# A 65-column stationary operand for the router logits with the narrow turns grouped, and a final output turned to token rows and scaled out of PSUM

## What was changed

The router's weights and biases become one flat buffer, and each logits matmul loads 65 columns of it instead of 36, so that 29 further output rows of PSUM bank 7 are written that nobody reads. The transposes of the 32 sample tokens, whose stationary operand has 32 columns, are no longer made at every k, but four at a time at k = 3 and k = 7. At the end, each final tile is transposed into three 128-token windows (the third overlaps the second) in six PSUM banks as it becomes ready; the sums of squares are taken per token with three small matmuls, the last tile's straight from its squares; the root and reciprocal are 128x3; ScalarE and VectorE each scale three 512-column halves on the way out of PSUM, and three transfers write token rows. GpSimd has no part in it any more. The root's table is asked for after the last sigmoid, ahead of the last square. The output changes its layout from (P, KD, T) to (T, D).

```diff
--- before.py
+++ after.py
@@ -24,6 +24,7 @@
 FF, FT = 3072, 24
 LAG, OUT_K = 7, 17
 G, EPG, NE, FH = 4, 8, 32, 256
+LW = 65
 WIN = 64
 PAIRS = NE // 2
 PASSES = -(-T // WIN)
@@ -72,7 +73,7 @@
 
 H_STAGE = {"ffn0": 0, "ple0": 1, "mix1": 2, "ffn1": 3, "ple1": 4, "fin": 5}
 LAYER = {"ffn0": 0, "ple0": 0, "mix1": 0, "ffn1": 1, "ple1": 1, "fin": 1}
-H_RSTD = {"ple0": 0, "mix1": 1, "ple1": 2, "fin": 3}
+H_RSTD = {"ple0": 0, "mix1": 1, "ple1": 2}
 PLE_BANK = (4, 5, 6, 0)
 ADD_BANK = (3, 7, 2)
 QL_BANK = (6, 7, 4, 5)
@@ -141,8 +142,9 @@
     hn_t = sb("hn", [P, KD, T])
     const = sb("const", [P, N_CONST])
     par = sb("par", [P, N_PAR])
-    w_r = sb("w_r", [P, 2, KD, G + NE])
-    b_r = sb("b_r", [P, 2, G + NE])
+    w_b = sb("w_r", [P, 2 * (KD + 1) * (G + NE)])
+    w_r = w_b[:, 0:2 * KD * (G + NE)].rearrange("p (l k n) -> p l k n", l=2, k=KD)
+    b_r = w_b[:, 2 * KD * (G + NE):].rearrange("p (l n) -> p l n", l=2)
     eps = sb("eps", [P, 3])
     pT = sb("std_rstd", [P, 2, T])
     std_t, rstd_t = pT[:, 0, :], pT[:, 1, :]
@@ -276,6 +278,7 @@
     y_none = sg.rearrange("p b t -> p (b t)")[:, 0:D]
     side_slot = [big[:, 2 * SLOT:3 * SLOT], big[:, 3 * SLOT:4 * SLOT], big[:, 4 * SLOT:5 * SLOT],
                  hn_t[:, :, :].rearrange("p k t -> p (k t)")[:, 0:SLOT], big[:, 0:SLOT], big[:, SLOT:2 * SLOT]]
+    y_tok = big[:, 0:3 * D].rearrange("p (t n) -> p t n", t=3)
     y12 = big[:, 0:6 * D].rearrange("p (k t n) -> p k t n", k=2, t=3)
     class Routing:
 
@@ -468,9 +471,10 @@
                 sp.wait_ge(sem("y12_in1"), 32)
                 sp.wait_ge(sem("y12_in2"), 32)
             load_slot(s)
-        for k in range(1, KD, 2):
-            sp.wait_ge(sem("y_p"), k // 2 + 1)
-            sp.dma_start(io["y_out"][:, k, :], hn_t[:, k, :]).then_inc(sem("out"), 16)
+        for t, (t0, tn) in enumerate(TOK):
+            sp.wait_ge(sem("y_a"), t + 1)
+            sp.wait_ge(sem("y_d"), t + 1)
+            sp.dma_start(io["y_out"][t0:t0 + tn, :], y_tok[P - tn:P, t, :]).then_inc(sem("out"), 16)
 
 
     @block.gpsimd
@@ -610,10 +614,6 @@
             load_keys(pool, chunk)
         moe0()
         moe1()
-        pool.wait_ge(sem("h_rstd"), 4)
-        for k in range(1, KD, 2):
-            pool.wait_ge(sem("h_gain"), 8 * H_STAGE["fin"] + k + 1)
-            pool.tensor_tensor(hn_t[:, k, :], hn_t[:, k, :], rstd_t[:, :], ALU.mult).then_inc(sem("y_p"), 1)
 
 
     @block.scalar
@@ -668,8 +668,8 @@
         act.wait_ge(sem("ckt_ps"), 1)
         nc.scalar.activation(ckt[:, 0:2, :].rearrange("p t c -> p (t c)"), bank(6), ACT.Copy).then_inc(sem("ckt"), 1)
         nc.scalar.activation(ckt[0:NS_, 2, :], ps[0:NS_, 7, 0:KV], ACT.Copy).then_inc(sem("ckt"), 1)
-        act.dma_start(w_r[:, :, :, :], io["w_r"]).then_inc(sem("wr_in"), 16)
-        act.dma_start(b_r[:, :, :], io["b_r"]).then_inc(sem("wr_in"), 16)
+        act.dma_start(w_r, io["w_r"]).then_inc(sem("wr_in"), 16)
+        act.dma_start(b_r, io["b_r"]).then_inc(sem("wr_in"), 16)
 
         def take_ql(h0, h1):
             for h in range(h0, h1):
@@ -872,8 +872,11 @@
                 nc.scalar.activation(SG[L][:, m % 4, :], SG[L][:, m % 4, :], ACT.Sigmoid).then_inc(sem("pg_sig"), 1)
                 if m >= 1:
                     square_h(NEXT[L], m - 1)
+            if L == 1:
+                nc.scalar.activation(eps[:, 2:3], eps[:, 0:1], ACT.Sqrt)
             square_h(NEXT[L], KD - 1)
-            root_h(NEXT[L])
+            if L == 0:
+                root_h(NEXT[L])
 
         act.wait_ge(sem("out"), 48)
         route_rows(0, q_hn, (q_std, q_rstd), q_lgs)
@@ -898,10 +901,13 @@
         experts1()
         ple_part(1)
 
-        for k in range(0, KD, 2):
-            act.wait_ge(sem("y_d"), k // 2 + 1)
-            act.dma_start(io["y_out"][:, k, :], hn_t[:, k, :]).then_inc(sem("out"), 16)
-        act.wait_ge(sem("out"), 16 * (4 + KD))
+        act.wait_ge(sem("h_ss"), H_STAGE["fin"] + 1)
+        nc.scalar.activation(tok_std, ps[:, 7, 0:3], ACT.Sqrt, bias=eps[:, 0:1], scale=1.0 / D).then_inc(sem("h_std"), 1)
+        act.wait_ge(sem("tok_r"), 3)
+        for t, (t0, tn) in enumerate(TOK):
+            nc.scalar.activation(y_tok[P - tn:P, t, 0:512], ps[P - tn:P, 1 + t, :], ACT.Copy,
+                                 scale=tok_rstd[P - tn:P, t:t + 1]).then_inc(sem("y_a"), 1)
+        act.wait_ge(sem("out"), 16 * (4 + 3))
 
 
     @block.vector
@@ -1462,8 +1468,9 @@
                 add_h(m, sg[:, m % 4, :])
                 dve.wait_ge(sem("h_upd"), 8 * H_STAGE[nxt] + m + 1)
                 gain(nxt, m, hn_t, g_nxt)
-            sum_sq(nxt, KD - 1)
-            rstd(nxt)
+            if L == 0:
+                sum_sq(nxt, KD - 1)
+                rstd(nxt)
 
         experts0()
         ple_part(0)
@@ -1553,8 +1560,12 @@
         dve.wait_ge(sem("out"), 64)
         experts1()
         ple_part(1)
-        for k in range(0, KD, 2):
-            nc.vector.tensor_tensor(hn_t[:, k, :], hn_t[:, k, :], rstd_t[:, :], ALU.mult).then_inc(sem("y_d"), 1)
+        dve.wait_ge(sem("h_std"), H_STAGE["fin"] + 1)
+        nc.vector.reciprocal(tok_rstd, tok_std).then_inc(sem("tok_r"), 1)
+        dve.wait_ge(sem("tok_r"), 3)
+        for t, (t0, tn) in enumerate(TOK):
+            nc.vector.tensor_scalar(y_tok[P - tn:P, t, 512:1024], ps[P - tn:P, 4 + t, :], tok_rstd[P - tn:P, t:t + 1], None, ALU.mult
+                                    ).then_inc(sem("y_d"), 1)
 
 
     @block.tensor
@@ -1775,7 +1786,8 @@
 
             pe.wait_ge(sem("scales"), 2)
             pe.wait_ge(sem("h_upd"), 8 * H_STAGE[f"ffn{L}"] + k + 1)
-            last = mm(ps[0:G + NE, 7, 0:T], w_r[:, L, k, :], h_t[:, k, :], start=(k == 0), stop=(k == KD - 1))
+            at = (L * KD + k) * (G + NE)
+            last = mm(ps[0:LW, 7, 0:T], w_b[:, at:at + LW], h_t[:, k, :], start=(k == 0), stop=(k == KD - 1))
             if k == KD - 1:
                 last.then_inc(sem("lg_ps"), 1)
             else:
@@ -1785,9 +1797,11 @@
             pe.wait_ge(sem("h_gain"), 8 * H_STAGE[f"ffn{L}"] + k + 1)
             if k == 4:
                 pe.wait_ge(sem("hr_a"), 6 * L + 3)
-            for t, (t0, tn) in enumerate(TOK):
-                last = nc.tensor.transpose(ps[0:tn, 4 + t, (k % 4) * P:(k % 4) * P + P], hn_t[:, k, t0:t0 + tn], ident)
+            for t in range(2):
+                nc.tensor.transpose(ps[:, 4 + t, (k % 4) * P:(k % 4) * P + P], hn_t[:, k, P * t:P * t + P], ident)
             if k % 4 == 3:
+                for j in range(k - 3, k + 1):
+                    last = nc.tensor.transpose(ps[0:NS_, 6, (j % 4) * P:(j % 4) * P + P], hn_t[:, j, NP_:T], ident)
                 last.then_inc(sem("hr_ps"), 1)
 
         for m in range(KD):
@@ -2336,7 +2350,26 @@
                 logits(1, m - 2)
                 turn_rows(1, m - 2)
         experts1()
-        sum_norm("fin")
+
+        def turn_out(k):
+
+            pe.wait_ge(sem("h_gain"), 8 * H_STAGE["fin"] + k + 1)
+            for t, w0 in enumerate((0, P, T - P)):
+                nc.tensor.transpose(ps[:, 1 + 3 * (k // 4) + t, (k % 4) * P:(k % 4) * P + P], hn_t[:, k, w0:w0 + P], ident)
+
+        for k in range(KD - 1):
+            if k == 4:
+                pe.wait_ge(sem("pg_z"), 8 + KD - 1)
+            turn_out(k)
+        pe.wait_ge(sem("h_std"), H_STAGE["fin"])
+        pe.wait_ge(sem("h_sum"), 8 * H_STAGE["fin"] + KD - 1)
+        for t, w0 in enumerate((0, P, T - P)):
+            mm(ps[:, 7, t:t + 1], SQ_SUM[1][:, w0:w0 + P], ones[:, 0:1], start=(t == 0), stop=False)
+        turn_out(KD - 1)
+        pe.wait_ge(sem("h_sq"), 8 * H_STAGE["fin"] + KD)
+        for t, w0 in enumerate((0, P, T - P)):
+            last = mm(ps[:, 7, t:t + 1], SQ_IN[1][:, (KD - 1) % 2, w0:w0 + P], ones[:, 0:1], start=False, stop=(t == 2))
+        last.then_inc(sem("h_ss"), 1)
 
 
 
@@ -2480,7 +2513,7 @@
     arrays = {k: np.ascontiguousarray(v) for k, v in arrays.items()}
     nc = bacc.Bacc("TRN2", target_bir_lowering=False, num_devices=1)
     io = {k: nc.dram_tensor(k, v.shape, mybir.dt.from_np(v.dtype), kind="ExternalInput").ap() for k, v in arrays.items()}
-    outs = {"y_out": (P, KD, T), "ckv_out": (P, 2, T), "kr_out": (RO, T), "vs_out": (P, FT, NS_)}
+    outs = {"y_out": (T, D), "ckv_out": (P, 2, T), "kr_out": (RO, T), "vs_out": (P, FT, NS_)}
     for k, shape in outs.items():
         io[k] = nc.dram_tensor(k, shape, FP, kind="ExternalOutput").ap()
     io["hn_rows"] = [nc.dram_tensor(f"hn_rows{L}", (T, D), FP).ap() for L in range(2)]
@@ -2489,7 +2522,7 @@
     build(nc, io)
     got = run_bass_kernel_spmd(nc, [arrays], core_ids=[0]).results[0]
     rows = lambda a: a.transpose(2, 1, 0).reshape(a.shape[2], -1)
-    y, c, v = rows(got["y_out"]), rows(got["ckv_out"]), rows(got["vs_out"])
+    y, c, v = np.asarray(got["y_out"]), rows(got["ckv_out"]), rows(got["vs_out"])
     r = got["kr_out"].T
     new = (1, DEC_B, DEC_S, -1)
     return (y[:NP_].reshape(1, NP_, D), y[NP_:].reshape(DEC_B, DEC_S, D),
```

## The computation

```python
for i in range(DEPTH):                                # 2 layers
    h = h + mixer[i](rmsnorm(h, g_mix[i]))
    h = h + hier_moe(rmsnorm(h, g_ffn[i]))
    h = h + sigmoid(rmsnorm(h, g_ple[i]) @ w_gate[i]) * (p[i] @ w_proj[i])
y = rmsnorm(h, g_final)                               # h * rsqrt(mean(h*h) + 1e-6) * g

# hier_moe(t): router of 4 groups x 8 experts, best group, top 2 of its 8 experts
pg = softmax(t @ w_rg + b_rg)                         # (288, 4)
le = t @ w_re + b_re                                  # (288, 32)
a = silu(t @ w_gate[e]) * (t @ w_up[e]) * gates       # 32 experts, hidden 256
out = sum over e of a @ w_down[e]
```

## Where the time went without the edit

| what | value |
|---|---|
| measured, median of 3 | 1042.32 us |
| profiled execution, its own time | 1045.94 us |
| its span | 1044.0 us |
| TensorE matmuls, busy | 970.9 us (93% of the span) |
| VectorE, ScalarE, GpSimd busy | 371.1, 177.8, 85.9 us |
| HBM traffic | 300.26 MB, mean 288 GB/s |
| 148 to 172 us: TensorE busy, DMA share | 24.00 of 24.00 us, 1.01 |
| 172 to 190 us: TensorE busy, DMA share | 17.63 of 18.00 us, 0.39 |
| 716 to 735 us: TensorE busy, DMA share | 19.00 of 19.00 us, 0.38 |
| weight load of 36, of 128 columns (median ns) | 111, 190 |
| y_out transfers: number, size, issue to landing | 8, 144 KB, 1.8 us |
| VectorE, 128x512 out of PSUM, line 1481 | 697 ns |
| 1.18 MB in y_out transfers, last bytes moved near | 1038.4 us |

### Its profile

One profiled execution on the slowest core, in us unless ns is written; L12 is line 12 of the kernel. 1 busy time (PEld: TensorE's weight loads), 2 busy tenths in 40 slices (PEclk: granted clock), 3 DMA queues, 4 the chain that ended last, 5 costly groups with the idle time before them and its releaser, 6 DMA issues.

```text
span 1044.0 us, 13565 instructions
## 1 busy us (share of the span) xinstructions
PE 970.9 (93%) x5271; PEld 592.6 (57%) x5271; DVE 371.1 (36%) x993; ACT 177.8 (17%) x370; POOL 85.9 (8%) x129
## 2 busy tenths in 40 slices
PE   6989999999989889999999999999999999978893
PEld 5766576565545355644468887777644444422472
DVE  4565323733332225521134554310542222211255
ACT  2122214111112003210021110001311111111221
POOL 2444000000000000000000000000111111110101
PEclk9999999999999989999999999999999999999997
DMA  9958798599999998803453332436599999999701
GB/s 359 370 158 271 268 421 346 237 421 421 421 418 421 420 421 358 344 8 154 161 215 123 124 123 104 152 119 247 203 386 419 417 419 416 420 419 421 296 35 46
DMA packets 56101, 300.26 MB, mean 288 GB/s; under 512 B 10178, under 2 KB 17538, under 8 KB 24034
## 3 DMA queue, kind: packets, MB, share of 16 engines
q1 hardware_dynamic: 44640, 277.18, 65.9%
q0 software_dynamic: 9376, 18.63, 5.5%
q10 hardware_dynamic: 2018, 3.53, 1.0%
HBM read 299.86 MB, written 11.51 MB: 298 GB/s over the span
## 4 chain that ended last, share of the span: by engine, by line
PE 69%; DMA 14%; issue 7%; DVE 4%; POOLq 3%; POOL 1%; ACT 1%; SPq 0%; ACTq 0%; DVEq 0%
DMA ring_sb<-stream 10%; PE ps L2268 9%; PE ps L2311 9%; PE ps L2124 8%; PE ps L2238 8%; PE ps L2133 4%; PE ps L1815 3%; PE ps L1799 3%; DMA scr_sb<-stream 3%; PE ps L1893 3%; PE ps L1884 3%; PE ps L1918 2%; POOLq L605 2%; PE ps L1926 2%; PE ps L2083 1%
## 5 line engine op out<-in xcount | busy, mean ns | idle before, releaser
L2268 PE MATMUL ps<-hn_sb,ring_sb 128*128 128x288 f32 x384 | 96.3, 407 | 0.0
L2311 PE MATMUL ps<-scr_sb,ring_sb 128*128 128x288 f32 x384 | 94.8, 406 | 0.0
L2238 PE MATMUL ps<-ring_sb,hn_sb 128*128 128x512 f32 x192 | 83.3, 593 | 0.0
L2311 PEld LDWEIGHTS ps<-scr_sb,ring_sb 128*128 128x128 f32 x384 | 72.2, 190 | 19.2
L2268 PEld LDWEIGHTS ps<-hn_sb,ring_sb 128*128 128x128 f32 x384 | 71.6, 190 | 18.7 <-issue 0.4
L2124 PE MATMUL ps<-ring_sb,scr_sb 128*64 128x512 f32 x312 | 71.5, 596 | 5.4 <-DMA ring_sb<-stream 5.3
L1815 PE MATMUL ps<-scr_sb,ring_sb 128*128 128x288 f32 x256 | 64.8, 407 | 1.5 <-DVE scr_sb L938 1.5
L2238 PEld LDWEIGHTS ps<-ring_sb,hn_sb 128*128 128x128 f32 x192 | 36.3, 190 | 45.0 <-issue 44.8
L1815 PEld LDWEIGHTS ps<-scr_sb,ring_sb 128*128 128x128 f32 x256 | 48.4, 190 | 16.0 <-DVE scr_sb L938 2.8
L500 POOL MEMSET scr_sb<- 128x1024 f32 x1 | 1.0, 952 | 632.3 <-DVE scr_sb L948 632.3
L2124 PEld LDWEIGHTS ps<-ring_sb,scr_sb 128*64 128x64 f32 x312 | 21.7, 137 | 52.1 <-issue 41.1
(11 more groups left out here) (341 smaller groups left out, 1275.5 us busy)
## 6 DMA issues: line engine op xcount, KB each, us to landing
ring_sb<-stream SPq DMA_DIRECT2D x194, 1024.0 KB, 20.1
scr_sb<-stream SPq DMA_DIRECT2D x46, 1024.0 KB, 20.7
ring_sb<-row_pages POOLq DMA_DIRECT2D x64, 128.0 KB, 5.2
hn_sb<-stream SPq DMA_DIRECT2D x8, 1024.0 KB, 24.2
scr_sb<-key_pages SPq DMA_DIRECT2D x24, 192.0 KB, 9.2
ring_sb<-key_pages SPq DMA_DIRECT2D x24, 192.0 KB, 6.1
scr_sb<-y_rows POOLq DMA_DIRECT2D x4, 512.0 KB, 5.7
scr_sb<-b_v SPq DMA_DIRECT2D x1, 1920.0 KB, 7.8
```

Source lines behind the costliest of these rows:

```text
L2238: last = mm(v_bank(unit), hn_t[:, k, P * t:P * t + P], ring(s, k % 4 * 512, 512), start=(k == 0), stop=(k == KD - 1))
L2268: last = mm(bank((i + 1) % 4, T), ring(s, (i % 2) * D + k * P, P), hn_t[:, k, :], start=(k == 0), stop=(k == KD - 1))
L2311: last = mm(bank((m + 1) % 4, T), ring(s, (at % 16) * P, P), uT[:, k, :], start=(k == 0), stop=(k == FT - 1))
```

## Measured

The edit saved 1.1% of the run time.

The changed kernel takes 1030.37 us (median of 4, 1028.65 to 1032.22), the kernel before 1042.29 us (median of 4, 1041.28 to 1043.19): 11.9 us less, ratio 0.989 with a 95% interval of 0.9873 to 0.9908. The forecast of 1036.5 us and its range of 1034.6 to 1039.0 us were too slow.

A forecast was written before the change was run, and what follows sets the result against it. TensorE was taken to set the pace in both output projections. Router 2.9 us plus end 3.3 us made 6.2, less a little lost in the expert stages' loads: 5.8 us, so 1036.5 us, range 1034.6 to 1039.0.

The forecast's parts named there:

- The router's part: Logits and turns in both layers: 0.24 us lost per tile, kept at two of eight tiles only, gain 2.9 us.
- the rest of the new end: From the last gain to the last issue, 8.7 us become 4.2; less 1.2 for the transfers, gain 3.3 us.
- its 8.7 us up to the last issue: Kernel before: from the last gain done at 1028.34 to the last y_out issue's end at 1037.04.
- 1.2 us that the larger transfers would add: Behind the last issue: 1.18 MB leaves within 1.5 us instead of four, charged 1.2 us.
- Two of its reasons: At the end: GpSimd's slow multiplies and the wide reciprocal go, within the end's 3.3 us gain.
- The third: At the end: the root's table load leaves the chain, within the end's 3.3 us gain.
- its loss: Router tiles: 0.24 us lost per tile where a narrow stationary operand comes or goes, its load not hidden.
- The way to a slower kernel: Expert stages shift against their loads, no router gain, token-row transfers drain slowly: 1044.0 us; slower by over 0.2%: 0.02.
- the 0.4 us that were not lost: Loads of the expert stages: a little of the 6.2 us sum gets lost there, leaving 5.8 us.

## Looking back

### Why the prediction was wrong

**The largest part of the 11.9 us was overlooked: GpSimd's closing DRAIN, 5.1 us.** The router's part gave 3.8 us and the rest of the new end 3.0. The kernel before had GpSimd multiply four of the eight final tiles. The last of them ended at 1036.69 us of the span, the last output landed near 1038.4 and ScalarE was through at 1038.7, but GpSimd's DRAIN ended only at 1043.80, 7.1 us after its last operation, and the kernel could not end before it. With nothing changed but all eight multiplies moved to VectorE, the kernel took 1034.77 us instead of 1041.96, and the time from the last gain to the end fell from 16.0 to 10.0 us. With one idle multiply put on GpSimd at the end of the changed kernel it took 1033.09 instead of 1030.37 us, and the DRAIN again ended 7.1 us after it. The prediction called GpSimd's multiplies slow and had them inside its 8.7 us up to the last issue; what it missed is 5.1 us more, behind the last transfer.

**The step that failed.** In the prediction the end was measured up to the issue of the last transfer, 8.7 us, and the stretch behind it was taken as the same in both kernels but for 1.2 us that the larger transfers would add. It was not: from the last issue to the span's end it took 7.0 us before and takes 3.2 us now, although the transfers do land later (3.1 us after issue against 1.8). The sign was on the page: the last bytes moved near 1038.4 us and the span ended at 1044.0, 5.6 us with neither a transfer nor a busy engine.

**What the prediction had right at the end.** Without the DRAIN the end gained 8.1 - 5.1 = 3.0 us, and 3.3 were forecast: 4.4 us up to the last issue where 4.5 were expected, less 1.3 to 1.4 behind it where 1.2 were. Two of its reasons hold as the trace shows them: the wide reciprocal goes (0.18 us where it took 1.95, and the root 0.26 where it took 0.50), and GpSimd's multiplies go, which took 3.94 us where VectorE alone makes all eight in 3.04. The third does not: the root's table load was named as leaving the chain, but it had not been in it. Before, it ended at 1029.71 us and the root began at 1030.10, held back by the sums on TensorE. The third scaled half on VectorE is done 2.20 us after the first began (2.1 forecast). The scaled halves on ScalarE took 1.97 us, not the 1.54 taken from plain copies.

**GpSimd beside VectorE.** VectorE made four multiplies of 128x288 in 3.35 us while GpSimd worked, 896 ns each on average, and eight in 3.04 us alone, at 450 ns each. The Trainium skill, "GPSIMD Engine Reference", section "Specifications", says that GpSimd's SBUF interfaces are shared with VectorE and that instructions of VectorE with two SBUF inputs contend for them; these multiplies have two SBUF inputs, and the trace agrees.

**What is known of closing DRAINs.** In the kernel before ScalarE's took 8 ns, SyncE's 122, TensorE's 1040 and VectorE's 3382 ns, nearly all of the last its multiplies. GpSimd's took 11,100 ns, some 4 us of it the multiplies themselves. The Trainium skill, "VectorE: DVE Perf Modes", section "The DRAIN you can't avoid", tells of DRAINs of a preamble and a postamble, on all five engines and of a constant 12 ns or so. Of the closing ones here only ScalarE's is near that; for GpSimd's the measured 7.1 us behind its last multiply decides. Why its DRAIN needs them, no run here shows.

**The router was undervalued by 0.9 us, the sum by 1.3.** The prediction had the place and the direction: the load of a 36-column stationary operand among wide ones is left in the open. In the kernel before that load begins together with its own matmul (157.92 us), after 0.39 us of waiting; a 65-column load begins 0.24 us ahead of its matmul. The prediction put the loss at 0.24 us a tile, let two of eight tiles in each layer keep it, for a gain of 2.9 us in all, and took 0.4 us off for what the expert stages would lose. No tile keeps it: the average tile fell from 4.96 to 4.70 us, and from the output projection's first matmul to the router's last transpose the kernel gained 2.1 us in layer 0 and 1.7 in layer 1, where TensorE waits 0.28 us for VectorE before the last transposes. With the router's part alone the kernel took 1038.45 us against 1041.96, 3.5 us less, with an interval of 2.7 to 5.6. No loss in the expert stages shows in that, but it is too wide to exclude one of 0.4 us.

The prediction held that the narrow transposes cost a tile its loss as well, so that grouping them would free six tiles and leave two. That was wrong. With the 65-column operand alone every tile takes 4.69 us, with the grouped transposes alone 4.97 on average. The transposes with a 32-column operand cost 0.11 us each, as much as wide ones, whether they stand alone or in fours, and their loads begin ahead of their matmuls (161.03 against 161.14 us in the kernel after). So fewer columns than 128 is not by itself what holds a load back; what it is about the 36-column one, no run here shows.

**The way to a slower kernel** (transfers of token rows that drain late, no gain from the router) did not come: 1.18 MB left in three transfers that landed 2.7 to 3.5 us after their issues.

In sum: 5.8 us were forecast. The DRAIN adds 5.1, the router 0.9 and the 0.4 us that were not lost; the rest of the end gave 0.3 less than forecast. 5.8 + 5.1 + 0.9 + 0.4 - 0.3 = 11.9.

### What to carry to other kernels

Read the end of a trace to its last line: if the last transfer lands and every engine is idle, but the span goes on, look at the closing DRAIN of each engine, and at GpSimd's first; an operation on GpSimd in the last 7 us of a kernel can be the one that ends it, even if nobody needs its result. Give the last elementwise work to VectorE or ScalarE: eight multiplies on VectorE alone took 3.04 us, four on each of VectorE and GpSimd 3.94. Look at where the weight load of a narrow stationary operand begins: if it begins with its own matmul, as the 36-column one did, try widening the operand with columns that nobody reads. The short transposes with 32 columns needed no regrouping.

### What the runs showed of the hardware that was not expected

- GpSimd's closing DRAIN ended 7.1 us after its last multiply, whether it had made four (1036.69 to 1043.80) or one (1023.65 to 1030.74), and again with four in the kernel with the router's part alone. After a series of transfers issued by GpSimd it lasted longer: it is on record for 12.0 us from 964.7 us in the kernel after, where the last issue ended near 965.6.
- The load of 65 stationary columns began under the matmul before it, that of 36 did not. The two logits matmuls and the change to the transposes take 160.92 - 160.44 = 0.48 us with 65 columns and 153.56 - 152.96 = 0.60 with 36. The rest of the 0.27 us per tile lies in the plain matmuls ahead of the logits (3.88 us against 3.98 from the first of them to the logits) and in the three transposes behind (0.33 against 0.38).
- The granted clock fell for short times at different places where the code is the same in both kernels: its mean from 380 to 390 us was 0.66 before and 1.00 after, and from 300 to 310 us 1.00 before and 0.66 after. Two spans taken once each differed by 17.0 us where the times differed by 11.9.
